# The last combine and normalisation of a two-layer decoder step: the tail's path for expert rows, sums and the affine

**Profile.** One profiled execution on the slowest core, in us unless ns is written; L12 is line 12 of the kernel. 1 busy time (PEld: TensorE's weight loads), 2 busy tenths in 40 slices (PEclk: granted clock), 3 DMA queues, 4 the chain that ended last, 5 costly groups with the idle time before them and its releaser, 6 DMA issues.

```text
span 1675.9 us, 21690 instructions
## 1 busy us (share of the span) xinstructions
PE 1468.3 (88%) x8385; PEld 1187.8 (71%) x8385; DVE 1098.3 (66%) x1357; ACT 701.9 (42%) x636; POOL 243.4 (15%) x318
## 2 busy tenths in 40 slices
PE   7999999869599999997989967997796799999985
PEld 5786788747478777774479956897474687778752
DVE  3526651436689888893569995704258688888855
ACT  3423022322367776771032113213123577777740
POOL 1100110001112221112200012200002022211213
PEclk9999999979799999998989997999898899999998
DMA  8610150472579999996662101601916599999984
GB/s 322 239 53 1 61 173 26 153 299 101 193 272 374 361 349 339 353 347 246 200 191 84 44 1 40 203 26 52 360 42 257 173 358 334 358 346 362 355 307 161
DMA packets 107042, 356.74 MB, mean 213 GB/s; under 512 B 12441, under 2 KB 42169, under 8 KB 90049
## 3 DMA queue, kind: packets, MB, share of 16 engines
q1 hardware_dynamic: 87952, 312.89, 51.5%
q0 software_dynamic: 15456, 38.98, 6.5%
q10 hardware_dynamic: 3553, 3.73, 0.7%
HBM read 343.33 MB, written 28.72 MB: 222 GB/s over the span
## 4 chain that ended last, share of the span: by engine, by line
PE 41%; DVE 25%; DMA 17%; issue 8%; ACT 6%; POOL 1%; DVEq 0%; SPq 0%; ACTq 0%; POOLq 0%
PE ps L632 15%; DMA raw<-in_w_gate_dram 13%; DVE wlo L1950 8%; PE ps L661 7%; PE ps L1216 3%; ACT whi L1517 3%; DVE xlo L1723 3%; PE ps L1079 3%; DVE wlo L1720 3%; PE ps L887 2%; DVE arena L2267 2%; PE ps L912 2%; PE ps L934 2%; DVE gb L2267 2%; PE ps L680 1%
## 5 line engine op out<-in xcount | busy, mean ns | idle before, releaser
L1950 DVE TENSOR_TENSOR wlo<-raw,whi 128x2048 fp32r<-128x2048 f32 x192 | 435.5, 2285 | 80.9 <-ACT whi L1517 80.6
L1517 ACT ACTIVATE whi<-raw 128x2048 fp32r<-128x2048 f32 x192 | 367.3, 1916 | 153.3 <-DMA raw<-in_w_down_dram 99.9
L1079 PE MATMUL ps<-whi,xhi 128*128 128x512 f32 x768 | 292.0, 407 | 32.6 <-issue 19.5
L1079 PE MATMUL ps<-wlo,xhi 128*128 128x512 f32 x768 | 285.3, 399 | 0.0
L1079 PE MATMUL ps<-whi,xlo 128*128 128x512 f32 x768 | 284.4, 397 | 0.0
L1079 PEld LDWEIGHTS ps<-whi,xhi 128*128 128x128 f32 x768 | 144.3, 191 | 70.1 <-issue 35.7
L1079 PEld LDWEIGHTS ps<-wlo,xhi 128*128 128x128 f32 x768 | 146.5, 191 | 34.8
L1079 PEld LDWEIGHTS ps<-whi,xlo 128*128 128x128 f32 x768 | 147.0, 191 | 32.9
L1723 DVE TENSOR_TENSOR xlo<-ps,xhi 128x1024 fp32r<-128x1024 f32 (+2 forms) x108 | 107.2, 994 | 74.4 <-ACT xhi L1347 34.8
L632 PE MATMUL ps<-whi,xhi 128*128 128x512 f32 (+1 forms) x400 | 132.7, 414 | 20.6 <-DVE wlo L1720 16.5
L1720 DVE TENSOR_TENSOR wlo<-raw,whi 128x2048 fp32r<-128x2048 f32 x48 | 108.8, 2286 | 59.2 <-ACT whi L1342 59.2
(11 more groups left out here) (336 smaller groups left out, 2080.7 us busy)
## 6 DMA issues: line engine op xcount, KB each, us to landing
raw<-in_w_gate_dram SPq DMA_DIRECT2D x66, 1024.0 KB, 8.6
raw<-in_w_up_dram SPq DMA_DIRECT2D x66, 1024.0 KB, 7.2
raw<-in_w_down_dram SPq DMA_DIRECT2D x64, 1024.0 KB, 7.2
raw<-in_cache_mem_k_dram SPq DMA_DIRECT2D x16, 1024.0 KB, 5.8
raw<-in_cache_mem_v_dram SPq DMA_DIRECT2D x16, 1024.0 KB, 5.8
raw<-in_w_k_dram SPq DMA_DIRECT2D x8, 1024.0 KB, 7.9
raw<-in_w_v_dram SPq DMA_DIRECT2D x8, 1024.0 KB, 9.8
raw<-in_w_q_dram SPq DMA_DIRECT2D x8, 1024.0 KB, 9.0
```

What stands on the lines that cost most here:

```text
L1079: mm = pe.matmul(ps[:, bank + half, :], x[:, k, :], w[s][:, at:at + 512], start=(k == 0 and n == 0), stop=(k == 2 * k_unit - 1 and n == 2))
L1517: act.activation(whi[s % RING][:, :], raw[r % RING][:, :], ACT.Copy).then_inc(sig("hi_made"), 1)
L1950: dve.tensor_tensor(wlo[s % RING][:, :], raw[r % RING][:, :], whi[s % RING][:, :].bitcast(F32), ALU.subtract).then_inc(sig("lo_made"), 1)
```

**Starting point.**

- Time, median of 3 runs: 1680.34 us (1677.65 to 1684.01)
- The profiled execution, its time: 1677.65 us
- Its span: 1675.9 us
- TensorE matmul busy: 1468.3 us (88%)
- VectorE busy: 1098.3 us (66%)
- ScalarE busy: 701.9 us (42%)
- GpSimd busy: 243.4 us (15%)
- HBM traffic over the span: 222 GB/s

**Reference program.**

```python
def layer_norm(x, g, b):
    mu = jnp.mean(xf, axis=-1, keepdims=True)
    var = jnp.mean(jnp.square(xf - mu), axis=-1, keepdims=True)
    y = (xf - mu) * lax.rsqrt(var + LN_EPS) * g + b
...
for l in range(DEPTH):
    ...
    hp = layer_norm(DN_ALPHA * hp + hier_moe(hp, *moe_w), ln_g[l, 2], ln_b[l, 2])
    hs = layer_norm(DN_ALPHA * hs + hier_moe(hs, *moe_w), ln_g[l, 2], ln_b[l, 2])
```

**Change tried.** In layer 1 the path through SyncE, TensorE and PSUM is taken out, and `combine`, so far layer 0's alone, serves layer 1 too. GpSimd fetches the rows in pairs into the double buffer; VectorE does both weighted sums, the statistics and the pass for mean and gain. In layer 1, for the four prompt tiles, ScalarE multiplies by `rstd` and GpSimd adds the bias; for the sample tile VectorE does both in one pass, as before. GpSimd issues each output's store. The sample tile, first before, is now last. In layer 0 the order of work is as it was.

```diff
--- before.py
+++ after.py
@@ -216,9 +216,6 @@
     share("history", [(name, 1) for name in ("ws_copied", "hist_copied", "hist_zeroed", "hist1_copied")])
     share("z_copied", [("z_copied", 4), ("b_copied", G4)])
     share("z_back", [("z_back", 2), ("b_mm", G4)])
-    share("tails_tr", [("tails_tr", 4), ("rows_summed", LASTT)])
-    share("flat_ready", [("flat_ready", 2), ("rows_ready", 1)])
-    share("x_landed", [("x_landed", 32), ("samples_back", 16)])
     share("norm_res", [(f"{stage}_res", TILES) for stage in ("out0", "o0", "out1", "o1")])
 
 
@@ -390,17 +387,6 @@
         gated_samples = area(7402, G4 * NS, "p (k n) -> p k n", k=G4)
         att_samples = area(9472, HD // P * P, "p (c n) -> p c n", c=HD // P)
 
-        LAST_ORDER = (LASTT,) + tuple(range(LASTT))
-        choice_diag = area(8448, 2 * LASTT * P, "p (t j n) -> p t j n", t=LASTT, j=2)
-        sample_back = area(6400, 2 * D, "p (j n) -> p j n", p=NS, j=2)
-
-        def wait_rows_back(eng, t):
-
-            if t == LASTT:
-                eng.wait_ge(sig("samples_back"), past("samples_back") + 16)
-            else:
-                eng.wait_ge(sig(f"raw_landed{t}"), landed_now[t] + 16)
-
         def sample_columns(tag, k):
 
             if tag == "out0":
@@ -594,14 +580,6 @@
                 if l < DEPTH - 1:
 
                     sp.wait_ge(again(l, "used"), 1 + 6 * n)
-                else:
-                    sp.wait_ge(sig("rows_ready"), past("rows_ready") + 1)
-                    by_row = y_dram.rearrange("(j r) n -> r j n", j=2)
-                    for t in LAST_ORDER:
-                        if t == LASTT:
-                            sp.dma_start(sample_back, by_row[SEQ:TOK]).then_inc(sig("samples_back"), 16)
-                        else:
-                            sp.dma_start(raw[t][:, :].rearrange("p (j n) -> p j n", j=2), by_row[t * P:(t + 1) * P]).then_inc(sig(f"raw_landed{t}"), 16)
 
 
         @block.tensor
@@ -1175,25 +1153,12 @@
                             one_block(i)
 
             def combine_columns(l):
+                if l == DEPTH - 1:
+                    return
                 pe.wait_ge(sig(f"xg{l}_lo"), past(f"xg{l}_lo") + EXPERTS)
                 pe.wait_ge(sig(f"hid{l}_lo"), past(f"hid{l}_lo") + EXPERTS)
                 pe.wait_ge(again(l, "tok"), 1)
                 pe.wait_ge(again(l, "copied"), 1)
-                if l == DEPTH - 1:
-                    pe.wait_ge(sig(f"scaled{l}"), past(f"scaled{l}") + TILES)
-                    halves = [slice(0, 512), slice(512, 1024)]
-                    for t in range(LASTT):
-                        for half in halves:
-                            pe.matmul(pair_flat(t)[:, half], ident[:, :], h[:, t, half], start=True, stop=False)
-                    for t in range(LASTT):
-                        wait_rows_back(pe, t)
-                        pe.wait_ge(sig("choice_diag"), 2 * (t + 1))
-                        for j in range(2):
-                            for half in halves:
-                                mm = pe.matmul(pair_flat(t)[:, half], choice_diag[:, t, j, :],
-                                               raw[t][:, j * D + half.start:j * D + half.stop], start=False, stop=(j == 1))
-                        mm.then_inc(sig("rows_summed"), 1)
-                    return
                 i = RAW[("mem", l + 1)]
                 pe.wait_ge(sig(f"raw_landed{i % RING}"), LANDED[i])
                 for m in range(MT):
@@ -1670,10 +1635,10 @@
                 experts(l)
                 further(l)
                 if l == DEPTH - 1:
-                    act.wait_ge(sig(f"slots{l}"), past(f"slots{l}") + 1)
                     for t in range(LASTT):
-                        for j in range(2):
-                            act.activation(choice_diag[:, t, j, :], ident[:, :], ACT.Copy, scale=rw[:, t, j:j + 1]).then_inc(sig("choice_diag"), 1)
+                        act.wait_ge(sig(LAST_NORM + "_rstd"), past(LAST_NORM + "_rstd") + t + 1)
+                        act.wait_ge(sig(LAST_NORM + "_gain"), past(LAST_NORM + "_gain") + t + 1)
+                        act.activation(h[:, t, :], h[:, t, :], ACT.Copy, scale=rstd[:, t:t + 1]).then_inc(sig("last_scaled"), 1)
                     return
                 act.wait_ge(again(l, "copied"), 1)
                 for m in range(MT):
@@ -2186,30 +2151,6 @@
                         with dve.If(n > i):
                             one_block(i)
 
-            def last_combine(l):
-
-                tag = f"moe{l}"
-                for n in range(TILES + 1):
-                    if n < TILES:
-                        t = LAST_ORDER[n]
-                        m = rows(t)
-                        hv = h[0:m, t, :]
-                        if t == LASTT:
-                            dve.wait_ge(sig(f"scaled{l}"), past(f"scaled{l}") + TILES)
-                            wait_rows_back(dve, t)
-                            link(dve.scalar_tensor_tensor(hv, sample_back[:, 0, :], rw[0:m, t, 0:1], hv, ALU.mult, ALU.add))
-                            link(dve.scalar_tensor_tensor(hv, sample_back[:, 1, :], rw[0:m, t, 1:2], hv, ALU.mult, ALU.add))
-                            summed = hv
-                        else:
-                            dve.wait_ge(sig("rows_summed"), past("rows_summed") + t + 1)
-                            summed = pair_flat(t)
-                        statistics(tag, n, m, [summed[:, 0:512], summed[:, 512:1024]])
-                    if n:
-                        before_m, before_t = rows(LAST_ORDER[n - 1]), LAST_ORDER[n - 1]
-                        add_bias(tag, n - 1, before_m, h[0:before_m, before_t, :], gb[0:before_m, 1, :])
-                    if n < TILES:
-                        normalise(tag, n, m, hv, summed, gb[0:m, 0, :], tag)
-
             def combine(l, lo_keys):
                 tag = f"moe{l}"
                 for t in range(TILES + 1):
@@ -2224,13 +2165,15 @@
                     if t >= 1:
                         m, hv = rows(t - 1), h[0:rows(t - 1), t - 1, :]
                         normalise(tag, t - 1, m, hv, hv, gb[0:m, 0, :], tag)
-                        add_bias(tag, t - 1, m, hv, gb[0:m, 1, :])
-                for t in range(3):
-                    columns_lo(tag, t, rows(t))
-                for key in lo_keys:
-                    make_lo(key)
-                for t in range(3, TILES):
-                    columns_lo(tag, t, rows(t))
+                        if tag != LAST_NORM or t == TILES:
+                            add_bias(tag, t - 1, m, hv, gb[0:m, 1, :])
+                if lo_keys:
+                    for t in range(3):
+                        columns_lo(tag, t, rows(t))
+                    for key in lo_keys:
+                        make_lo(key)
+                    for t in range(3, TILES):
+                        columns_lo(tag, t, rows(t))
 
             def conv_layer():
                 dve.wait_ge(sig("hist1_tr"), 1)
@@ -2378,10 +2321,7 @@
                 router(l)
                 experts(l)
                 further(l)
-                if l < DEPTH - 1:
-                    combine(l, [("wglu", g) for g in range(G4)])
-                else:
-                    last_combine(l)
+                combine(l, [("wglu", g) for g in range(G4)] if l < DEPTH - 1 else [])
 
 
         @block.gpsimd
@@ -2550,19 +2490,6 @@
                 for par in range(2):
                     pool.wait_ge(sig(f"y{par}_stored"), 16 * (l + 1) * EXPERTS // 2)
 
-                if l == DEPTH - 1:
-                    pool.wait_ge(sig("marked"), 2 * DEPTH * EXPERTS)
-                    pool.tensor_tensor(wait_mark[:, 0:1], minus_half[0:1, :], minus_half[0:1, :], ALU.add).then_inc(sig("rows_ready"), 1)
-                    for n in range(TILES + 1):
-                        if n < TILES:
-                            reciprocal_deviation(tag, n, rows(LAST_ORDER[n]))
-                        if n:
-                            t = LAST_ORDER[n - 1]
-                            pool.wait_ge(sig("last_row"), n)
-                            out = y_prompt[0, t * P:(t + 1) * P, :] if t < LASTT else y_sample.rearrange("b t n -> (b t) n")
-                            pool.dma_start(out, h[0:rows(t), t, :]).then_inc(sig("stored"), 16)
-                    return
-
                 def fetch(t):
                     m = rows(t)
                     if t >= 2:
@@ -2577,6 +2504,20 @@
                         reciprocal_deviation(tag, t, rows(t))
                     if t + 2 < TILES:
                         fetch(t + 2)
+                    if l < DEPTH - 1 or t == 0:
+                        continue
+                    m, hv = rows(t - 1), h[0:rows(t - 1), t - 1, :]
+                    if t == TILES:
+                        pool.wait_ge(sig("last_row"), 1)
+                    else:
+                        if t == 1:
+                            pool.wait_ge(sig("gb_landed"), GB_LOADS[tag])
+                        pool.wait_ge(sig("last_scaled"), t)
```

(5 more changed lines are left out.)

**Estimate beforehand.** The tail, where nothing overlaps the change, is paid in full: VectorE's work and stalls end at 1678.5 us, GpSimd adds about 1.3, and the last store issues at about 1680, 12.7 us later. Forecast 1693 us, range 1687 to 1699.

**Outcome.** Change in run time: +0.88%.

The kernel after takes 1692.1 us (median of 9 runs, 1684.04 to 1707.36), the kernel before 1679.66 us (median of 9, 1677.65 to 1684.01). The ratio is 1.0088, with a 95% interval of 1.0066 to 1.0109: slower by 11 to 18 us. These two medians alone give 1.0074. The record lists 26 runs of the kernel after in all; their median is 1694.9 us, 15.2 us above the kernel before.

The account below looks back on a forecast made before the run.

Parts of the forecast that it names:

- ten weighted passes come in: In the tail, VectorE gets two weighted passes of 1.28 us for each of five tiles, 13 us, 10.4 us more than before.
- four bias passes leave: In the tail, the change takes four bias passes off VectorE, about 5 us.
- VectorE's own work: In the tail, five times two sums, statistics of 1.3 us and a gain pass, and one last affine: 28 us.
- the start: VectorE's new work in the tail starts 5.3 us after the first fetch, at about 1645.9 us.
- the double buffer's stall at the third tile: In the tail, VectorE waits 3 us for the third tile's rows, with 5.3 us for a landing.
- the stall at the fifth tile: In the tail, VectorE waits 1.5 us for the fifth tile's rows, with 5.3 us for a landing.
- GpSimd's additions: Bias additions in the tail, 2 us for one; GpSimd adds about 1.3 us after VectorE's end; 3 us or more would cost more.
- which engine sets the end: In the tail, VectorE's work was followed to 1678.5 us, GpSimd adding about 1.3 us, last store issued at about 1680.
- The other end that was thought possible: Rows landing in 3.7 us and cheap GpSimd additions: tail loss 8 us, 1688 us; chance of within 0.5%: 0.18.

**Why the prediction was right, and where a term was off.**

**The main cause.** The kernel became slower because VectorE was given the weighted sums that TensorE had made beside it. VectorE had no room for them: before the change its passes already followed each other without a gap from 1650.3 to 1666.9 us, where the last store is issued at 1667.2. With only this done to the kernel before, the stretch from the last scatter's landing to the last store's issue grew from 27.0 to 37.8 us, and the kernel's time by a ratio of 1.0087, where the whole change gave 1.0088. This stretch is called the tail below. Kernels with the parts of the change taken back give the rest. The sizes after the first step rest on single traces, as the intervals of the kernels' times all overlap, and they hold in this order only:

| what differs from the kernel before | tail | step |
|---|---|---|
| nothing | 27.04 us | |
| weighted sums on VectorE | 37.84 us | +10.80 |
| also: GpSimd fetches in pairs, all ahead, samples last | 39.43 us | +1.59 |
| also: fetches through a double buffer | 41.03 us | +1.60 |
| also: bias through ScalarE and GpSimd (the kernel after) | 42.25 us | +1.22 |

**The forecast.** 1693 us was forecast, 1687 to 1699 as the range; 1692.1 was measured. The forecast said 12.7 us slower; the medians of nine differ by 12.4 us, but the ratio's interval spans 11 to 18 us, all 26 recorded runs of the kernel after have a median 15.2 us above, and the tail in the traces is 15.2 us longer. That 12.7 and 12.4 lie so close is in part luck. From the landing of the last scatter the forecast comes to a tail of 39.8 us (1640.16 to 1680), against 42.3 us measured, and that gap of 2.4 us is what is left of larger ones that partly cancel: VectorE ended 3.6 us later than forecast by this count, and the last store followed 1.2 us sooner.

**Right: ten weighted passes come in, eight of them new, four bias passes leave.** Each pass that ran undisturbed measured 1.28 us. VectorE's own work was put at 28 us. The terms named for it add up to 27.0; the five short passes that combine the statistics, 0.2 us each, make up the rest. In the trace VectorE's part lasts 35.7 us, of which it stood idle for 3.5 us and some 4.5 us are drawn-out passes, and 27.7 us remain.

**Off by a little: the start.** The forecast put the landing of the last scatter at 1640.8 us before the change, which is the start of a small GpSimd instruction that follows it; the landing is at 1640.16, so the tail was 27.0 us and not 26.5. VectorE's first pass was put at 1645.9, 5.7 us behind the landing. It came at 1647.25, 6.3 us behind its own landing, which fell 0.8 us later in that trace.

**Right: the double buffer's stall at the third tile.** 3 us forecast, 2.92 measured. The third fetch is issued only after the first tile's deviation. From its issue to VectorE's pass on its rows it took 5.2 us where 5.3 was supposed (8.1 in layer 0, where weight loads ran beside it). With all fetches issued ahead the stall was gone and the tail 4.0 us shorter.

**Off: the stall at the fifth tile.** 1.5 us was forecast from a landing of 5.3 us. The samples' pair of 32 rows landed 2.6 us after its issue while VectorE was still on the fourth tile, so there was no wait.

**Off, and the largest miss: GpSimd's additions.** The forecast had 2 us for one of them and 1.3 us of GpSimd beyond VectorE's end. An addition that nothing held up took 2.33 us, and that part was near; the last store's issue followed VectorE's end by only 0.3 us. What was left out is that the two engines hold each other up: VectorE's passes beside an addition took 2.17 to 3.29 us instead of 1.28, and additions took up to 3.10 us. With the additions cut to one column the tail was 37.4 us instead of 42.3, so they cost 4.8 us in all. VectorE ended at 1682.9 in the trace where 1678.5 was forecast, and the last store was issued at 1683.2 where 1680 was forecast; 0.8 us of both is the later landing.

**Wrong: which engine sets the end.** The forecast followed VectorE to the end. In the chain of the kernel after, everything long from 1664.9 on is GpSimd's: 5 to 6 us a tile of deviation, addition, waiting and store issue, in one queue that also issues the fetches. The 5 us credited for taking four passes off VectorE were therefore not gained. With the bias back on VectorE the tail was 1.2 us shorter than with the split (the times, ratios 1.0099 and 1.0088, don't tell them apart); only where the fetches were ahead did the split win, 38.2 against 39.4 us.

**The other end that was thought possible**, a loss of only 8 us, needed rows that land in 3.7 us and cheap additions. From the fetch's issue to VectorE's pass it took 5.2 us at the third tile, and the additions were dear.

**What stays open.** Five kernels between the two were run: with the sums alone, with the fetches or the bias or both put back, and with additions of one column. Their ratios, taken times 1679.66 us, exceed what the tails give by 2 to 6 us (18.3 against 12.4 us with the sums moved and the fetches ahead, 14.6 against 10.8 us with the sums alone). The intervals, 5 to 9 us to either side, cover this, and the seven traces, one for each kernel, can't settle whether anything ahead of the tail differs (the last scatter landed anywhere from 1639.6 to 1653.9 us in them). The sizes above are those of the tails. The order in which the samples come and the engine that issues the fetches were changed only together; their 1.6 us isn't divided. Which part of the 4.8 us of the additions is GpSimd's busy queue and which the passes that wait beside them isn't divided either; the drawn-out passes come to some 4.5 us.

**What to carry to other kernels.**

In a tail with nothing behind it, count what each engine does per tile and leave work on an otherwise idle engine, even if its way is longer: TensorE's sums through PSUM took 21 us of its time and, beside VectorE's other passes, left VectorE idle for only 0.59 us. When work is moved off the busiest engine, price the receiving engine's whole in-order queue, with the fetches and stores that it issues, and look whether the two engines slow each other. A buffer that is idle by then (here the weights') saved 1.6 to 4.0 us of tail over a tight double buffer whose next fetch waits behind a computation.

**What the runs showed of the hardware.**

VectorE and GpSimd wait for each other, each until the other's instruction ends, where both read their tiles from SBUF, the on-chip memory that holds `h`. In the kernel after, the addition on GpSimd ran 1679.53 to 1681.86 and VectorE's pass, begun at 1679.65, ended 1.08 us later. It reads as a wait until the addition's end and then the rest of a pass of 1.28 us; the passes of 2.39 and 2.17 us ended 1.1 us after an addition too. Another addition, begun at 1673.74, took 3.10 us: VectorE's sum pass beside it ended at 1674.63, and from there it is 2.2 us to the addition's end. ScalarE's passes over the same tile `h` took 1.15 us in each of the four tiles, beside VectorE's passes too.

It also reaches GpSimd's tiniest work. Where VectorE's gain pass beside it read the tile from PSUM, the memory in which TensorE's sums lie, as in the kernel before, the power for `rstd` (128x1) took 0.57 us, by the timeline of POOL:

```profile
1653.17 0.57 POOL L2427 TENSOR_TENSOR rstd<-ve,minus_half 128x1 f32<-128x1 f32 x1
...
1656.96 0.57 POOL L2427 TENSOR_TENSOR rstd<-ve,minus_half 128x1 f32<-128x1 f32 x1
```

Where VectorE read both its tiles from SBUF, as in its bias pass with the sums and every bias on VectorE and the fetches ahead, it took 1.58 us:

```profile
1655.50 1.58 POOL L2373 TENSOR_TENSOR rstd<-ve,minus_half 128x1 f32<-128x1 f32 x1
...
1662.05 1.58 POOL L2373 TENSOR_TENSOR rstd<-ve,minus_half 128x1 f32<-128x1 f32 x1
```

The Trainium skill, page "SBUF — State Buffer", section "Who interferes with whom", says that a VectorE instruction with two SBUF inputs contends with a GpSimd instruction that reads SBUF, that the pair of ports the two engines share is an exclusive lock, and that a VectorE instruction with at most one SBUF input, outside the two-port modes, doesn't contend. These traces agree in all three: 1.58 us for the small power beside a pass with two SBUF inputs, 3.29 us for the pass that waited an addition out, 0.57 us beside a pass with one input in PSUM.

The Trainium skill's page "Perfetto Trace Analysis", section "Optimizing Scalar/DVE Operations", warns that moving work between VectorE and GpSimd might not help, as the two share an SBUF read port. The traces here agree in part: moving the bias made the tail 1.2 us longer with the double buffer, and 1.2 us shorter without it.

TensorE's granted clock in the tail shows in the table by stretches. The first row is before and the second after; the columns are TensorE, its weight loads, VectorE, ScalarE and GpSimd busy, then the clock, the DMA share and GB/s.

```profile
1641.00:1660.00 19.00, 17.68 (x42) 7.52 (x40) 14.87 (x20) 0.00 (x0) 6.73 (x9) 1.00 0.72 270
```

```profile
1641.00:1660.00 19.00, 0.00 (x0) 0.00 (x0) 9.62 (x12) 1.15 (x1) 10.39 (x13) 0.50 0.51 182
```

Before, TensorE was busy for 17.68 of 19 us at 1.00, the level of 2.4 GHz. After, it was idle at 0.50, the level of 1.2 GHz. This costs nothing, since it has no work there, but it lowers the mean granted clock of the whole run from 0.949 to 0.934. The last 49 us at 0.50 after, against the last 15 us or so at 0.63 before, make up 0.011 of that fall of 0.015 (49 x 0.50 / 1692.5 less 15 x 0.37 / 1675.9); up to there both traces show 0.95. It isn't to be read as a slower chip.
